# Mixer B by turns of two steps, with one quotient for both steps and another spread of the work between them

## The edit

The steps of a unit are grouped in turns: two steps of 256 queries make a turn, and the small step is a turn of its own. Scores, exponentials and values are issued for a whole turn; the two steps of a turn own value banks 4 and 5, and one logarithm, one exponential and one multiplication (bN, bM) form the quotient of both. The values of turn k follow the fills of turn k+1 and wait for the quotient of turn k-1. The multiplication by the bias factors (bE) and the one of the quotient (bM) are separate items, placed by the list's clock. The output product goes tile by half tile, one unit later than before, between the projections; in each unit of the second half the credit is total/5.5, with a share of 1.5 for the small turn. Short items (bKT, bKC, the 64 column projections) go into slots of their own. Output tiles 8 to 16 use banks 2 to 5 in place of 6 and 7.

```diff
+def turns_of_B():
+    out, i = [], 0
+    while i < len(STEPS_B):
+        j = i + 1
+        if j < len(STEPS_B) and STEPS_B[j][0] == STEPS_B[i][0] and STEPS_B[i][1] % 2 == 0 and STEPS_B[i][1] < 8:
+            out.append([i, j])
+            i += 2
+        else:
+            out.append([i])
+            i += 1
+    return out
+
+
+TURNS_B = turns_of_B()
+TURN_OF_B = {n: (k, i) for k, turn in enumerate(TURNS_B) for i, n in enumerate(turn)}
+
+
+class StageB:
+
+    def __init__(self, order, li):
+        self.order, self.li = order, li
+        self.big, self.small, self.at, self.ready = deque(), [], {}, {}
+
+    def kv(self, t0, t1):
         for t in range(t0, t1):
-            fills.append((("bKV", li, t), 8 * mm_ns(256)))
+            self.big.append((("bKV", self.li, t), 8 * mm_ns(256)))
             if t % 2 == 1 or t == 16:
-                fills.append((("bKT", li, t // 2), 4 * mm_ns(128)))
-
-    def q(u, ch):
-        fills.append((("bQ", li, u, ch), 8 * mm_ns(512 if ch < 4 else 64)))
-
-    fills.append((("bCL", li), 0))
-    kv(0, 2)
-    q(0, 0)
-    kv(2, 6)
-    q(0, 1)
-    kv(6, 8)
-    turn = 0
-
-    def norms_before(item):
+                self.big.append((("bKT", self.li, t // 2), 4 * mm_ns(128)))
+
+    def q(self, u, ch):
+        self.big.append((("bQ", self.li, u, ch), 8 * mm_ns(512 if ch < 4 else 64)))
+
+    def out(self, t, halves=None):
+        for dh in halves or sum_halves(t):
+            self.big.append((("bO", self.li, t, dh), 8 * mm_ns(512)))
+
+    def put(self, item, ns):
+        order, li = self.order, self.li
         if item[0] == "bKV":
             order.need(("NT", ("N", li), item[2]))
         elif item[0] == "bQ" and item[2] == 0:
             for t in range(4 * item[3], min(4 * item[3] + 4, NT)):
                 order.need(("NT", ("N", li), t))
-
-    def blocked(item):
-        return item[0] == "bO" and not lastu.get(min(item[2] // 2, 8), 10 ** 9) <= turn
-
-    def give():
-        item, ns = fills.popleft()
-        norms_before(item)
         order.put(item, ns)
-        if item[0] == "bO":
+        self.at[item] = order.clk
+        if item[0] == "bO" and item[3] == 1:
             order.normalise(("M", li, TG_OF[item[2]]), item[2])
+
+    def sort_head(self):
+        while self.big and (self.big[0][0][0] in ("bKT", "bKC") or self.big[0][0][0] == "bQ" and self.big[0][0][3] == 4):
+            item, ns = self.big.popleft()
+            at = self.at.get(("bKV", self.li, min(2 * item[2] + 1, 16)), 0) + 1500 if item[0] == "bKT" else 0
+            self.small.append((at, item, ns))
+
+    def blocked(self):
+        item = self.big[0][0]
+        return item[0] == "bO" and not self.ready.get(min(item[2] // 2, 8), 1e18) <= self.order.clk
+
+    def give(self):
+        self.sort_head()
+        if not self.big or self.blocked():
+            return None
+        item, ns = self.big.popleft()
+        self.put(item, ns)
+        self.sort_head()
         return ns
 
-    def until(item):
-        while item not in order.done:
-            give()
-
-    def wanted(n):
-        u, qq, subs = STEPS_B[n]
-        until(("bQ", li, u, min(qq // 2, 4)))
-        for sub in subs:
-            until(("bKC", li) if sub[2] == 17 else ("bKT", li, sub[2] // 2))
-
+    def slot(self):
+        self.sort_head()
+        for i, (at, item, ns) in enumerate(self.small):
+            if at <= self.order.clk:
+                self.small.pop(i)
+                self.put(item, ns)
+                return
+
+    def until(self, item):
+        while item not in self.order.done:
+            self.sort_head()
+            if any(x[1] == item for x in self.small):
+                while item not in self.order.done:
+                    _, it, ns = self.small.pop(0)
+                    self.put(it, ns)
+            else:
+                self.give()
+
+    def wanted(self, turn):
+        for n in turn:
+            u, qq, subs = STEPS_B[n]
+            self.until(("bQ", self.li, u, min(qq // 2, 4)))
+            for sub in subs:
+                self.until(("bKC", self.li) if sub[2] == 17 else ("bKT", self.li, sub[2] // 2))
+
+    def scores(self, turn):
+        for i, n in enumerate(turn):
+            self.order.put(("bqk", self.li, n), 0 if i + 1 < len(turn) else 150 + 220 * len(turn))
...
+def stage_B(order, li):
+    st = StageB(order, li)
+    st.big.append((("bCL", li), 0))
+    st.kv(0, 2)
+    st.q(0, 0)
+    st.kv(2, 4)
+    st.kv(4, 6)
+    st.q(0, 1)
+    st.kv(6, 8)
     order.put(("EB", li))
-    wanted(0)
-    order.put(("bqk", li, 0), 230)
+    st.wanted(TURNS_B[0])
+    st.scores(TURNS_B[0])
     credit, rate = 0.0, 0.0
-    late = []
-    for n in range(N + TRAIL + 1):
-        turn = n
-        if n < N:
-            u, qq, subs = STEPS_B[n]
-            if n == 0 or STEPS_B[n - 1][0] != u:
-                tg = 0 if qq < 4 else 1
-                if tg == 0:
+    K = len(TURNS_B)
+    for k in range(K + 1):
+        if k < K:
+            turn = TURNS_B[k]
+            u, qq, _ = STEPS_B[turn[0]]
+            if qq in (0, 4):
+                if qq == 0:
                     if u < 7:
-                        q(u + 1, 0)
-                        q(u + 1, 1)
+                        st.q(u + 1, 0)
+                        st.kv(8 + u, 9 + u) if u < 6 else st.kv(14, 17)
+                        st.q(u + 1, 1)
                     else:
                         for ch in (2, 3, 4):
-                            q(0, ch)
-                        fills.append((("bKC", li), 2 * mm_ns(128)))
+                            st.q(0, ch)
+                        st.big.append((("bKC", li), 2 * mm_ns(128)))
+                else:
+                    outs = [t for t in (u - 1, 7 if u == 7 else -1) if t >= 0]
                     if u < 7:
-                        kv(8 + u, 9 + u) if u < 6 else kv(14, 17)
-                else:
-                    fills.append((("bO", li, u), 16 * mm_ns(512)))
-                    if u < 7:
-                        for ch in (2, 3, 4):
-                            q(u + 1, ch)
+                        st.q(u + 1, 2)
+                        if outs:
+                            st.out(outs[0], (0,))
+                        st.q(u + 1, 3)
+                        if outs:
+                            st.out(outs[0], (1,))
+                        st.q(u + 1, 4)
                     else:
+                        for t in outs:
+                            st.out(t)
                         for t in TG[1]:
-                            fills.append((("bO", li, t), 16 * mm_ns(512)))
-                total = sum(ns for it, ns in fills if it[0] != "bO" or it[2] < 8)
-                rate, credit = total * 1.02 / (4 if tg == 0 else 5), 0.0
-            order.put(("bexp", li, n))
-        for x in [x for x in late if x[0] <= n]:
-            late.remove(x)
-            order.put(x[1])
-            u, qq, _ = STEPS_B[x[1][2]]
-            if u == 7:
-                lastu[qq] = n + 1
-        if n + 1 < N:
-            wanted(n + 1)
-            order.put(("bqk", li, n + 1), 230)
-        if n < N:
-            credit += rate
-        while fills and credit > 0 and not blocked(fills[0][0]):
-            credit -= give()
-        if TRAIL <= n < N + TRAIL:
-            order.put(("bpv", li, n - TRAIL), 430)
-            late.append((n + 1, ("bN", li, n - TRAIL)))
-    turn = 10 ** 9
-    while fills:
-        give()
+                            st.out(t)
+                total = sum(ns for it, ns in st.big if it[0] != "bO" or it[2] < 8)
+                rate, credit = total * 1.02 / (4 if qq == 0 else 5.5), 0.0
+            for i, n in enumerate(turn):
+                order.put(("bexp", li, n))
+                order.later(1200 + 1000 * i, ("bE", li, n))
+            credit += rate * (len(turn) if qq < 8 else 1.5)
+        prev = TURNS_B[k - 1] if k else []
+        st.slot()
+        while credit > 1000:
+            ns = st.give()
+            if ns is None:
+                break
+            credit -= ns
+        st.slot()
+        for n in prev:
+            order.need_if(("bE", li, n))
+            order.need_if(("bM", li, k - 2))
+            order.put(("bpv", li, n), 480)
+        if prev:
+            order.put(("bN", li, k - 1))
+            order.later(1500, ("bM", li, k - 1), 0)
+        for n in prev:
+            if STEPS_B[n][0] == 7:
+                st.ready[STEPS_B[n][1]] = order.clk + 2800
+        if k + 1 < K:
+            st.wanted(TURNS_B[k + 1])
+            st.scores(TURNS_B[k + 1])
+    order.need_if(("bM", li, K - 2))
+    order.need_if(("bM", li, K - 1))
+    while st.big:
+        if st.give() is None:
+            order.clk += 300
...
+        elif kind == "bO" and it[2] >= 8:
+            out[it] = (2, 3, 4, 5)[tail % 4]
+            tail += 1
+            continue
         elif kind == "bO":
-            keys = [it + (dh,) for dh in sum_halves(it[2] if kind == "bO" else it[3])]
+            keys = [it]
         elif kind == "EF":
...
```

(75 more changed lines are left out.)

## What the kernel has to compute

```python
# mixer B: q (B,Q,KVH,G,hd)  k,v (B,K,KVH,hd)  sink (KVH,G)
s = jnp.einsum('bqngd,bknd->bngqk', q, k) * (B_HD ** -0.5)
s = s + jnp.transpose(bias, (2, 3, 0, 1))[None]
sk = jnp.broadcast_to(sink[None, :, :, None, None], s.shape[:-1] + (1,))
p = jax.nn.softmax(jnp.concatenate([s, sk], axis=-1), axis=-1)[..., :-1]
o = jnp.einsum('bngqk,bknd->bqngd', p, v)
...
# the trunk, for each layer
h = rms_norm(x, norm_mix_g[i])
x = x + mixer(h)                      # mixer B: qkv = h @ b_w_qkv, attention, o @ b_w_o
x = x + jnp.square(jax.nn.relu(rms_norm(x, norm_mlp_g[i]) @ w_up)) @ w_down
```

## The kernel as it stood

| what | value |
|---|---|
| runs of the kernel before | 3835.36 us median of 3, from 3620.2 to 3951.16 us |
| the profiled execution | 3616.69 us; its span on the slowest core 3615.7 us |
| spans of the cores | 3606.9 to 3615.7 us |
| mean granted clock of TensorE, by core | 0.992 to 0.994 |
| TensorE busy | 3327.1 us (92% of the span) |
| VectorE busy | 1913.6 us (53%) |
| ScalarE busy | 1464.3 us (40%) |
| chain that ended last, by engine | PE 77%, issue 8%, DVE 6%, ACT 4%, POOL 3%, DMA 1% |

### Its profile

How to read it: one execution, slowest core, us unless ns; L and a number is a source line. 1 busy time by engine, 2 the same in 40 slices (tenths; PEclk the granted TensorE clock), 3 DMA queues, 4 the chain that set the end, 5 groups by cost and what they waited for, 6 DMA issues and landing times.

```text
span 3615.7 us, 77352 instructions; the slowest of 8 cores (3606.9 to 3615.7 us)
## 1 busy us (share of the span) xinstructions
PE 3327.1 (92%) x25597; PEld 1855.3 (51%) x25980; DVE 1913.6 (53%) x3824; ACT 1464.3 (40%) x2787; POOL 789.2 (22%) x1392
## 2 busy tenths in 40 slices
PE   6898897999998889999989889979999988899999
PEld 4666665444444544444456666644444454444444
DVE  5456667545435664354454655665454466633444
ACT  4565566213124752131246656562121256412222
POOL 2545443101010001010135544430101000001110
PEclk9999999999999999999999999999999999999999
DMA  6524231456463115463653432405555432256563
GB/s 144 82 54 63 49 58 26 57 66 81 61 83 47 28 19 72 69 88 53 85 75 59 63 52 49 65 15 68 70 71 76 65 44 30 30 81 87 100 92 87
DMA packets 355307, 231.88 MB, mean 64 GB/s; under 512 B 95178, under 2 KB 313268, under 8 KB 354932
## 3 DMA queue, kind: packets, MB, share of 16 engines
q0 software_dynamic: 275648, 173.24, 38.0%
q1 hardware_dynamic: 79284, 53.68, 4.8%
HBM read 356.43 MB, written 43.78 MB: 111 GB/s over the span
## 4 chain that ended last, share of the span: by engine, by line
PE 77%; issue 8%; DVE 6%; ACT 4%; POOL 3%; DMA 1%; DVEq 0%; ACTq 0%; POOLq 0%; SPq 0%
PE ps L1342 24%; PE ps L1309 24%; PE ps L1088 6%; PE ps L1133 5%; PE ps L1058 3%; PE ps L1292 3%; PE ps L1105 3%; PE ps L1177 2%; PE ps L1272 2%; PE ps L1357 1%; DVE X L1515 1%; ACT ARENA L1447 1%; DVE ARENA L1539 1%; PE ps L1223 1%; POOL ARENA L1875 1%
## 5 line engine op out<-in xcount | busy, mean ns | idle before, releaser
L1309 PE MATMUL ps<-HT,RING 128*128 128x512 bf16 (+1 forms) x5008 | 917.1, 341 | 6.7 <-issue 1.1
L1342 PE MATMUL ps<-RING,ARENA 128*128 128x512 bf16 x4012 | 890.2, 379 | 5.3 <-DMA RING<-mlp_w_down 0.8
L1515 DVE TENSOR_TENSOR X<-ps,X 128x512 f32<-128x512 f32 x832 | 569.7, 690 | 606.1 <-PE ps L1342 460.8
L1504 ACT ACTIVATE ARENA<-ps 128x512 f32<-128x512 f32 (+1 forms) x640 | 321.1, 522 | 1294.1 <-PE ps L1309 1284.1
L1309 PEld LDWEIGHTS ps<-HT,RING 128*128 128x128 bf16 x5120 | 430.1, 98 | 483.0 <-issue 4.9
L1773 DVE TENSOR_TENSOR ARENA<-ARENA 128x512 bf16<-128x512 f32 (+1 forms) x640 | 372.5, 598 | 540.5 <-ACT ARENA L1504 540.5
L1342 PEld LDWEIGHTS ps<-RING,ARENA 128*128 128x128 bf16 x4096 | 398.4, 98 | 471.7 <-issue 2.3
L1447 ACT ACTIVATE ARENA<-ps 128x1024 bf16<-128x1024 f32 (+2 forms) x608 | 554.1, 960 | 181.2 <-PE ps L1058 178.9
L1793 POOL DMA_DIRECT2D RING<-mlp_w_up x128 | 113.0, 885 | 1359.4 <-PE ps L1342 399.4
L1088 PE MATMUL ps<-ARENA 128*128 128x129 bf16 x4640 | 335.0, 221 | 9.2 <-DVE ARENA L1630 5.3
L1088 PEld LDWEIGHTS ps<-ARENA 128*128 128x128 bf16 x4640 | 287.8, 99 | 60.0 <-issue 26.2
(11 more groups left out here) (119 smaller groups left out, 2989.3 us busy)
## 6 DMA issues: line engine op xcount, KB each, us to landing
RING<-mlp_w_up POOLq DMA_DIRECT2D x128, 512.0 KB, 9.4
RING<-mlp_w_down POOLq DMA_DIRECT2D x128, 512.0 KB, 17.7
a_k_prompt<-ARENA SPq DMA_DIRECT2D x128, 128.0 KB, 1.9
a_v_prompt<-ARENA SPq DMA_DIRECT2D x128, 128.0 KB, 2.0
RING<-a_w_qkv POOLq DMA_DIRECT2D x48, 256.0 KB, 7.5
RING<-b_w_qkv POOLq DMA_DIRECT2D x18, 512.0 KB, 7.8
X<-x_prompt SPq DMA_DIRECT2D x16, 512.0 KB, 8.5
y_prompt<-ARENA SPq DMA_DIRECT2D x16, 512.0 KB, 2.7
```

Of the source, the lines that this page charges most:

```text
L1309: m = pe.matmul(PS[bank][:, 0:m1 - m0], ring_w(w, 256)[:, c, (fcc % 2) * 128:(fcc % 2) * 128 + 128], hT_ap(c, m0, m1), start=(c == 0), sto ...
L1342: m = pe.matmul(PS[bank][0:R, :], AT_ap(fcc, lc, lc + R), ring_o(w, fcc % 2, dh), start=(fcc == 0), stop=(fcc == 7))
L1504: act.activation(out=rel_ap(relus % 3, m1 - m0), in_=PS[BANK[it]][:, 0:m1 - m0], func=AF.Relu).then_inc(a_relu.sem, a_relu.up(it[1:]))
L1515: return dve.tensor_tensor(X[0:R, t, dh * 512:dh * 512 + 512], PS[bank][0:R, :], X[0:R, t, dh * 512:dh * 512 + 512], ALU.add)
```

## Measured

The kernel now needs 2.0% more time.

The kernel with the change takes 3690.3 us (median of 4, from 3689.39 to 3693.97), against 3617.78 and 3620.20 us for the two undisturbed runs of the kernel before, 3619.0 us on average. The ratio is 1.0198, with a 95% interval from 1.0183 to 1.0213: some 71 us slower.

What follows compares the result with a forecast made beforehand. TensorE was taken to bound mixer B, with only its idle time to gain. Terms of 5.5 and 8 us make 13.5 us a stage, 27 us for two: 3616.7 - 27 = 3590 us, range 3567 to 3614 us.

Steps and rivals of the forecast that it cites:

- TensorE sets the time in mixer B, and its columns stay as they are: Mixer B's second half: TensorE busy 96.05 of 111 us, columns unchanged, so only idle time, 15 us there, can go.
- Output tiles on four other banks end the waits at the stage's end, 5.5 us a stage: Stage's end: output tiles 8 to 16 on four other banks take 5.5 of 6.1 us of waits for X.
- Half tiles between the projections take 8 us a stage: Units: spread half tiles and short items take most of 4.4 us and half of 8.4 us of waits, 8 us.
- The quotient needs 2.5 us for two steps, the fills have about 3 us, so it should just hide: Each turn: values wait for the previous turn's quotient, 2.5 us for two steps, just hidden by about 3 us of fills.
- If it doesn't hide, 1 us in each of 40 turns and two stages, 3670 us: Values' wait in mixer B, if the quotient isn't hidden: 80 us added, 27 us taken, 3670 us; no own chance given.
- The joint quotient counts for nothing: ScalarE: two passes of 457 and 405 ns a step become two longer ones for two steps; no gain counted.

## Afterwards

### Why the prediction was wrong

The main cause of the outcome is the place of one instruction in VectorE's queue. The change put the multiplication that ends a turn's quotient behind the copy of a projection which TensorE had yet to compute (in 15 of the 40 turns of a stage, behind the addition of half an output tile), while both value banks stood full until that multiplication was done. TensorE waited 89.3 us for it, in 62 waits, and the kernel took 3690.3 us against 3619.0. With that multiplication alone moved ahead of the fills (the projections and output tiles between two groups of values) it took 3623.6 us, and the wait was 10.2 us. The Trainium skill, page "PSUM — Partial Sum Buffer", section "Engine vs sequencer instructions", says that the queues of ScalarE, VectorE and GpSimdE are strict FIFO. The trace agrees: VectorE was idle for 2.41 us ahead of the copy, with the multiplication's inputs ready for the last 0.9 us of them.

- *TensorE sets the time in mixer B, and its columns stay as they are.* The first is right, and it is why each wait added there went to the end: the stage grew by 31.7 us in layer 1 and 38.3 us in layer 3, and TensorE's waits in it from 34.5 to 60.0 and from 34.1 to 58.9 us. The second holds for the columns and not for their time: with the granted clock in the second half of the units at 0.88 and 0.87, where it had been 1.00, the same matmuls kept TensorE busy for 219.3 us in place of 212.8, and 222.2 in place of 208.6 (the trace before lacks 28 of 2098 matmul records there, so its figures are a little low). The forecast had no term for that.
- *Output tiles on four other banks end the waits at the stage's end, 5.5 us a stage.* Right: transposes and output products waited 4.7 and 1.4 us for the addition to the residual X, and wait nothing and 0.5 us after, and the end of the stage, which had 6.8 us of idle time, has none. Of this gain 0.8 us in layer 3 and 2.3 us in layer 1 were lost again, since projections now wait for that addition between the half tiles.
- *Half tiles between the projections take 8 us a stage.* The waits that were meant went, 4.4 us of output products behind a projection's copy and 7.8 of the 8.4 us for normalised tiles. But the step was short of a term of its own: it didn't ask how many fills stand in each turn. In the second half the turn behind the small one got a single projection of 1.9 us, while ScalarE had 4.9 us of passes queued for it, as the kernel with the early multiplication shows (a quotient's two, 1.3 us, the squares for a normalisation, 1.6 us, two exponentials, 1.9 us). With the multiplication early, lowering the threshold from 1000 to 500 ns, which puts half an output tile in that turn, took 48 us more off: 3575.2 us, below the 3590 us forecast. Some 32 us of that are waits and 13 us are TensorE's busy time, in two stages.
- *The quotient needs 2.5 us for two steps, the fills have about 3 us, so it should just hide.* This is the step that failed. The length of the quotient was fair: in a full turn the passes took 0.69 and 0.63 us and the multiplication 0.68 us, 2.0 us. The 3 us for the fills stood on no row, and many turns have a single projection of 1.9 us; but with the multiplication put early these sufficed, so that isn't what failed. What the step left out is where VectorE's list has the multiplication. The list's clock moves on only when an item is put, so an item due 1500 ns later lands behind the whole projection and its copy. Where that projection is the turn's last fill, the quotient ends by its end plus a copy and a multiplication, 0.69 + 0.68 us and the handovers, however long the projection is.
- *If it doesn't hide, 1 us in each of 40 turns and two stages, 3670 us.* This rival came true in what it says of the wait, at 1.4 us in 62 of the 80 turns. It named no reason for the wait, and its 3670 us lay outside the range of 3567 to 3614 us; all that is slower by over 2%, from 3689 us, was given 4 in 100, on a comparison of durations alone.
- *The joint quotient counts for nothing.* Not in this kernel: with the quotient of each step by itself, in the same late place, it took 3671.9 us, 18 us less. The joint quotient costs where the values wait for it; it is not the main cause.

The late place by itself is harmless. In the kernel before, whose steps alternate between two value banks, the same multiplication behind the fills gave 3609.8 us, 0.25% faster. That it hurts since a turn of two steps owns both banks, and leaves no slack of a step, is the reading that fits both runs; a changed kernel with other banks was not run.

Not every microsecond is accounted for. Of the 77 us between the two profiled executions 70 lie in mixer B: some 50 are waits of TensorE and some 20 its longer busy time. The other 7 lie outside the changed stages, and their cause stays open. The slower matmuls aren't a plain effect of the waits' sum: with the threshold at 500 and the multiplication late TensorE waited 48.4 us in layer 1 and was busy for 207.1 us, at a granted clock of 0.98 in the second half of the units.

### What to carry to other kernels

When a change moves an item in a list that is shared by in-order engines, read what stands ahead of it on its own engine, and when that will be ready. An item that frees a buffer belongs ahead of anything that waits for work not yet done, above all where a larger batch has just used up the spare buffer. A comparison of durations (a quotient of 2.5 us against fills of 3 us) says that a wait can hide, and not that it will.

### What the runs showed of the hardware

The clock fell though none of TensorE's named waits in mixer B was longer than 2.2 us. In the second half of the units the granted clock was 0.87 over 134 us (layer 3), with stretches of 10 us between 0.67 and 1.00, where the kernel before had 1.00 over 106 us. Nor did the sum of the waits set it: of two kernels with 30.4 and 48.4 us of waits in layer 1, the one with more had 0.98 there, and the other 0.93. In this stretch of the changed kernel (timeline of TensorE, 3170 to 3216 us) eight matmuls of 512 columns take 3.44 us, and the next eight of the same shape 1.89 us:

```profile
3172.97 3.44 PE L1368 MATMUL ps<-RING,ARENA 128*128 128x512 bf16 x8
...
3177.35 1.89 PE L1368 MATMUL ps<-RING,ARENA 128*128 128x512 bf16 x8 [0.50 <-DVE X L1590]
```

The first runs at about the lower of the two levels, 1.2 GHz, the second at 2.4 GHz. The Trainium skill, page "TensorE: Matmul & The Clock Gate", section "A second HAM failure mode: psum-queue depth-cycling", tells of a kernel in which short idle times between groups of matmuls made the clock swing between its two levels while the median matmul kept its 379 ns. The trace agrees: the output product's matmuls in mixer B have a median of 379 ns in both kernels, while the longest took 389 ns before and 634 ns after.

Passes over two PSUM banks were cheaper than two single ones: the logarithm of 512 columns took 0.69 us, against 2 x 0.473 us for 256 columns, and the multiplication 0.68 us against 2 x 0.422 us. And a stage gave back more than its waits: with 16 us of them gone it was 23.6 us shorter, while the granted clock in its second half rose from 0.93 to 0.98.
